# Two buffers refilled by halves, in place of three refilled whole, for the expert table of a PEER layer

## The chip, the cores and the metric

The kernel runs on one core of a Trainium2 chip. The metric is the device time of one execution in microseconds, as the median of several runs. The matrix engine is called PE (PEld for its weight loads), the vector engine DVE, the scalar engine ACT, GpSimd POOL, and the engine that issues plain transfers SP. "The slices" are the span cut into 40 equal parts.

## What is computed

One step of a one-layer decoder trunk over 288 tokens (256 prompt tokens and 8 times 4 sampled ones) of width 2048: an mLSTM and S5 mixer, then a PEER layer, a gated projection and a final norm. Only the PEER layer matters here. For each token it picks 8 x 16 of 16384 experts, weights them and sums their rows:

```python
def peer_ffn(c, w_q, keys, U, V):
    ...
    idx = e1 * PEER_KEYS + e2
    g = jax.nn.softmax(vs, axis=-1)
    ...
        ub = jnp.take(U, ib, axis=0)
        act = jax.nn.gelu(jnp.einsum('thkd,td->thk', ub, xb).astype(f32)) * gb
        vb = jnp.take(V, ib, axis=0)
        return jnp.einsum('thk,thkd->td', act.astype(V.dtype), vb).astype(c.dtype)
```

V (`peer_v`) has 16384 rows of 2048 float32, 128 MB.

## The kernel before

The kernel gathers the rows of U that each token wants and takes the dot products. For the 256 prompt tokens it then doesn't gather V: it scatters the weights of each token into a dense matrix `dense` (128 x 2 x 128 x 128: partition a, token group i, b, token t) and multiplies all of V by it. V is seen as `v_v`, (a b) d -> a b d, so that tile b holds the rows a * 128 + b for the 128 partitions a: each partition reads one row of 8 KB, and the rows of neighbouring partitions lie 1 MB apart.

**A tile.** There are 128 tiles (`PK`) of 128 x 2048 float32, 1 MB each. float32 accuracy is had from float32r matmuls by splitting both sides in a high and a low part. For each half `hf` of 1024 columns of a tile, ACT copies the loaded half into `vh[:, hf, :]` (L1452) and DVE subtracts this from the loaded half to give the low part, `vl[n][:, hf, :]` (L1615). ACT and DVE also split the weights, one tile ahead (`gates_high` L1440, `gates_low` L1607). PE multiplies (weights high + weights low) x V high (L1298) and weights high x V low (L1303), 9 matmuls for half 0 and 12 for half 1, into eight banks of PSUM. The 512 columns that no bank has room for (token group 1, columns 0 to 511) are made otherwise: POOL gathers 128 `late_row` pieces of 256 KB (L1193), one per tile, three buffers deep, and DVE adds them (`late_add`, L1603).

**The buffers.** `ring` holds 128 x 2 x 4096 float32, 4 MB. Three quarters of it, `vn[0]` to `vn[2]`, are the buffers for V; `v_high` has the last quarter, 2 halves. The low part is written in place: `vl[n]` lies on `vn[n]`. So a buffer of V is in use from its load until PE is through with the low part of the tile's second half.

**The order.** SP issues one load per tile (L1132), for b from 3 on when `v_done` is at 2b - 4, which is when PE has finished tile b - 3. `v_done` counts halves finished by PE, `vh_done` halves copied by ACT, `vl_done` low halves made by DVE, `nat_row_in{n}` loads landed in buffer n. ACT waits for the load before half 0 and for `v_done` at 2b + hf - 1 before it writes `vh[:, hf]`. The first three loads go out before the stage, when the last gathered rows of U in these quarters have been read (`wait_row_read`); `rows[0]` to `rows[3]` of the gather of U are the four quarters of the ring. PE's loop has 6 tiles in a trip, 20 trips, with 2 tiles ahead and 6 behind it written out.

**Beside it.** The 32 sampled tokens are done by gathered rows: POOL gathers 64 rows of 1 MB in all (`sample_rows` L1201, two buffers `srow`), 32 of U for the dot products (`sample_dot`, tiles 1 to 64) and 32 of V for the sum (`sample_add` L1593, from tile 67 on), about one in two tiles, each worked off by DVE in two halves of 1024 columns. After the stage, the loads of `w_ple_gate` take the two `natural` buffers, the first 2 MB of the ring.

Of the kernel before, what the change touches and what calls it, by code (L numbers as in the profile page):

```python
# [30 lines left out]
D = 2048  # L31
# [76 lines left out]
def build(nc, ins, outs):  # L108
    ctx = ExitStack()
    with ctx:  # L110
# [100 lines left out]
        ds = bass.ds  # L211
# [895 lines left out]
        u_rows, v_rows = ins["peer_u"][0], ins["peer_v"][0]  # L1107
        v_v = v_rows.rearrange("(a b) d -> a b d", b=PK)
        vh = alias("v_high", ring_at + 16384, 2, 1024)
        vn = [ring[:, 0, 0:D], ring[:, 0, D:2 * D], ring[:, 1, D:2 * D]]  # L1110
        vl = [alias(f"v_low{n}", ring_at + at, 2, 1024) for n, at in enumerate((0, 8192, 16384 + 8192))]
        otok = wk(19700, 2, D)
        DG = 512
        vb = [low[:, KD * T + 2 * D:KD * T + 2 * D + DG], wk(O_OH + 2048, 1, DG)[:, 0, :]]
# [11 lines left out]
        def sp_peer(sp):  # L1126

            sp.wait_ge(sem("q_used"), 4 * KD)
            sp.dma_start(keyn, ins["peer_keys"][0].rearrange("h c k d -> k (h c) d")).then_inc(sem("key_in"), 16)

            def v_in(b, n):
                sp.dma_start(vn[n], v_v[:, b, :].rearrange("a b d -> a (b d)") if not isinstance(b, int) else v_v[:, b, :]  # L1132
                             ).then_inc(sem(f"nat_row_in{n}"), 16)

            for n, r in enumerate((0, 1, 3)):
                wait_row_read(sp, NG - 1 - (NG - 1 - r) % NR)
                v_in(n, n)
            with sp.Fori(1, PK // 3) as i:
                for n in range(3):
                    sp.wait_ge(sem("v_done"), i * 6 + (2 * n - 4))  # L1140
                    v_in(ds(i * 3 + n, 1), n)
            for b in range(PK // 3 * 3, PK):
                sp.wait_ge(sem("v_done"), 2 * b - 4)
                v_in(b, b % 3)

        def pool_peer(pool):

# [71 lines left out]
        def pe_peer(pe):  # L1219
            pe.wait_ge(sem("key_in"), 16)  # L1220
            for g in range(2):
                for j in range(4):
                    h = 4 * g + j
                    m = pe.transpose(ps[g][:, j * P:(j + 1) * P], keyn[:, 2 * h:2 * h + 2, :].rearrange("p a b -> p (a b)"),
                                     ident[:])
                m.then_inc(sem("key_done"), 1)
            pe.wait_ge(sem("key_copied"), 2)
            pe.wait_ge(sem("tile_freed"), sum(TRIPLE["wq"]))

            for i in range(3):  # L1230
                for g in range(2):
                    if i == 2:
                        pe.wait_ge(sem("ffn_copied"), 2)
                        pe.wait_ge(sem("scr_copied"), 2 * g + 2)
                    for j in range(4):
                        for c in range(2):
                            at = slice(64 * c, 64 * c + 64)
                            lhs = qpT[at, 4 * g + j, i * P:(i + 1) * P] if i < 2 else flat(qS[at, 4 * g + j])
                            m = pe.matmul(ps[(4 if i == 1 else 0) + 2 * g + c][:, j * P:(j + 1) * P], lhs,
                                          keyT[64 * c:64 * c + 64, 4 * g + j, :], start=True, stop=True)  # L1240
                            if j == 3:
                                m.then_inc(sem("scr_done"), 1)

            def tokens(bank, of):

                for k in range(KD):
                    at = bank + k // 4
                    out = ps[at][:, (k % 4) * P:(k % 4 + 1) * P]
                    c_h, c_l = of(k)
                    pe.matmul(out, c_h, identr, start=True, stop=False)  # L1250
                    m = pe.matmul(out, c_l, identr, start=False, stop=True)
                    if k % 4 == 3:
                        m.then_inc(sem("c_done"), 1)

            pe.wait_ge(sem("ffn_copied"), 1)
            pe.wait_ge(sem("scr_copied"), 16)
            tokens(0, lambda k: (ffn_h[:, k, 0:P], ffn_l[:, k, 0:P]))
            pe.wait_ge(sem("ffn_copied"), 4)
            tokens(4, lambda k: (flat(fs_h[:, k]), flat(fs_l[:, k])))
            pe.wait_ge(sem("cs_copied"), 8)  # L1260
            tokens(4, lambda k: (ffn_h[:, k, P:2 * P], ffn_l[:, k, P:2 * P]))

            def spread(g):
                s = g % 2
                if g < 32:
                    pe.wait_ge(sem("oh_act"), g + 1)
                else:
                    pe.wait_ge(sem("oh_pool"), g - 31)
                    pe.wait_ge(sem("oh_dve"), g - 31)
                if g >= 2:  # L1270
                    pe.wait_ge(sem("g_copied"), g - 1)
                for j in range(4):
                    m = pe.matmul(ps[2 + s][:, j * P:(j + 1) * P], ohA[s][:, j, :], ohB[s][:, j, :], start=True, stop=True)  # L1273
                m.then_inc(sem("g_done"), 1)

            for i in range(2):
                pe.wait_ge(sem("val_ready"), i + 1)
                pe.wait_ge(sem("dot_done"), by_dve[P * (i + 1)])
                for q in range(3):
                    a = e12[:, q, COLS[i]] if q < 2 else val[:, COLS[i]]  # L1280
                    m = pe.transpose(ps[i][:, q * P:(q + 1) * P], a, ident[:])  # L1281
                m.then_inc(sem("ex3_done"), 1)
                for g in range(32 * i, 32 * i + 32):
                    spread(g)


            pe.wait_ge(sem("g_copied"), 64)

            def tile(b, slot, n, first, last):
                for hf in range(2):  # L1290
                    pe.wait_ge(sem("vh_done"), b * 2 + (hf + 1))
                    if hf == 0:
                        pe.wait_ge(sem("al_done"), b + 1)
                    for i in range(2):
                        a_h, a_l = (a[:, slot, i * P:(i + 1) * P] for a in (act_h, act_l))
                        for a in (a_h, a_l):
                            for c in range(i * (1 - hf), 2):
                                pe.matmul(ps[4 * i + 2 * hf + c], a, vh[:, hf, 512 * c:512 * c + 512],  # L1298
                                          start=first and a is a_h, stop=False)
                    pe.wait_ge(sem("vl_done"), b * 2 + (hf + 1))  # L1300
                    for i in range(2):
                        for c in range(i * (1 - hf), 2):
                            m = pe.matmul(ps[4 * i + 2 * hf + c], act_h[:, slot, i * P:(i + 1) * P],  # L1303
                                          vl[n][:, hf, 512 * c:512 * c + 512], start=False, stop=last)
                    m.then_inc(sem("v_done"), 1)

            for b in range(2):
                tile(b, b, b, b == 0, False)
            with pe.Fori(0, (PK - 2) // 6 - 1) as i:
                for j in range(2, 8):  # L1310
                    tile(i * 6 + j, j % 2, j % 3, False, False)
            for b in range(PK - 6, PK):
                tile(b, b % 2, b % 3, False, b == PK - 1)

            pe.wait_ge(sem("s_used"), 2 * NS_)
            for k in range(KD):
                c = k // 4
                pe.wait_ge(sem("o_copied0"), c + 1)
                pe.wait_ge(sem("o_copied1"), c + 1)
                if k % 4 >= 2:  # L1320
                    pe.wait_ge(sem("pv_added"), k - 1)
                bank = ps[c + 4 * (k % 2)]
                for i in range(2):
                    pe.transpose(bank[:, i * P:(i + 1) * P], otok[:, i, k * P:(k + 1) * P], ident[:])  # L1324
                pe.matmul(bank[:, TP:T], acc[:, k * P:(k + 1) * P], sel, start=True, stop=True).then_inc(sem("turned"), 1)

        def act_peer(act, o):
# [115 lines left out]
            for b in range(PK):  # L1443
# [2 lines left out]
                    o.do(act.activation(val[:, COLS[2]], val[:, COLS[2]], ACT.Gelu_apprx_tanh), sem("act_gates"))  # L1446
                for hf in range(2):
                    if hf == 0:
                        act.wait_ge(sem(f"nat_row_in{b % 3}"), 16 * (b // 3 + 2))
                    if b >= 1:  # L1450
                        act.wait_ge(sem("v_done"), 2 * b + hf - 1)
                    o.do(act.copy(vh[:, hf, :], vn[b % 3][:, 1024 * hf:1024 * hf + 1024]), sem("vh_done"))  # L1452
                if b + 1 < PK:
                    gates_high(b + 1)
            act.wait_ge(sem("v_done"), 2 * PK)
# [3 lines left out]
        def dve_peer(v, o):  # L1459
# [152 lines left out]
            for b in range(PK):  # L1612
                for hf in range(2):
                    v.wait_ge(sem("vh_done"), 2 * b + hf + 1)
                    o.do(v.tensor_tensor(vl[b % 3][:, hf, :], vn[b % 3][:, 1024 * hf:1024 * hf + 1024],  # L1615
                                         vh[:, hf, :].bitcast(F32), ALU.subtract), sem("vl_done"))
                if b + 1 < PK:
                    gates_low(b + 1)
# [559 lines left out]
```

## Time and profile before

| | |
|---|---|
| median of 3 runs | 2284.85 us |
| lowest and highest | 2280.79 and 2289.6 us |
| the profiled execution's own time | 2284.85 us |
| its span in the profile | 2283.0 us |
| mean granted clock of PE | 0.816 |
| busy over the span | PE 69%, DVE 80%, ACT 38%, POOL 37% |
| mean DMA traffic | 271 GB/s |
| loads of `peer_v` by SP | 128 of 1 MB, 7.9 us to landing (median) |

Busy shares are means over stages that have different limits. The change touches only the stage over V, from about 1460 to 2104 us, so this stretch is to be read by itself. In a timeline row, the number behind the start is the duration, and the bracket says how long the engine stood idle before it and what ended the wait; rows of like instructions that follow each other are merged (x3).

### The profile page before, as it was taken

What the parts mean: (1) busy time and instruction counts of PE and PEld (TensorE: products, weight loads), DVE (VectorE), ACT (ScalarE), POOL (GpSimd) and SP (SyncE); (2) the same over time, 40 slices, a digit from 0 to 9 for tenths busy, and PEclk for the clock granted to TensorE, in tenths of its full rate; (3) what the DMA queues carried; (4) which work ended last, traced back from release to release, by engine and by line L of the source; (5) the groups of instructions that cost most, each with busy time, mean ns of one, the idle gap of its engine ahead of it and who ended that gap; (6) DMA issues with size and microseconds to landing.
All of it is one profiled execution on the core that took longest, in us unless ns stands there. A gap on an engine that the chain in (4) does not pass through costs nothing. (4 is left out here: it accounts for less than half of the span.)

```text
span 2283.0 us, 24585 instructions
## 1 busy us (share of the span) xinstructions
PE 1582.1 (69%) x8027; PEld 1308.3 (57%) x8027; DVE 1822.5 (80%) x2819; ACT 871.0 (38%) x1500; POOL 834.8 (37%) x593
## 2 busy tenths in 40 slices
PE   8999999888978000000222223799999999999897
PEld 6777777668978000000121122677778777777796
DVE  4587873476665999998899985699999999998566
ACT  3200003212345122122777782444444444444443
POOL 0000000000000688887777776743444444442000
PEclk9999999778988555555555556999999999999898
DMA  7234433344543999999999993399999999998263
GB/s 207 82 111 147 140 118 127 100 148 146 162 112 108 411 422 419 409 422 393 397 420 404 421 422 165 121 364 370 371 368 377 361 368 361 376 367 288 87 166 97
DMA packets 238876, 619.56 MB, mean 271 GB/s; under 512 B 26388, under 2 KB 172436, under 8 KB 180628
## 3 DMA queue, kind: packets, MB, share of 16 engines
q0 software_dynamic: 56320, 369.13, 39.9%
q1 hardware_dynamic: 182484, 249.61, 32.8%
q8 instruction: 28, 0.46, 0.1%
q14 instruction: 44, 0.36, 0.0%
HBM read 606.56 MB, written 12.13 MB: 271 GB/s over the span
## 5 line engine op out<-in xcount | busy, mean ns | idle before, releaser
L1452 ACT CAST v_high<-ring 128x1024 fp32r<-128x1024 f32 x256 | 268.8, 1053 | 332.2 <-DMA ring<-in_peer_v 190.5
L1615 DVE TENSOR_TENSOR v_low<-ring,v_high 128x1024 fp32r<-128x1024 f32 x256 | 309.7, 1222 | 23.3 <-ACT v_high L1452 19.2
L264 PE MATMUL ps<-low,ring 128*128 128x288 f32 x1280 | 313.6, 408 | 4.4 <-DMA ring<-in_w_in 3.4
L1298 PE MATMUL ps<-v_high,act_h 128*128 128x512 f32 x896 | 293.7, 397 | 5.4 <-ACT v_high L1452 5.0
L1298 PE MATMUL ps<-v_high,act_l 128*128 128x512 f32 x896 | 292.3, 396 | 0.0
L264 PEld LDWEIGHTS ps<-low,ring 128*128 128x128 f32 x1280 | 244.3, 191 | 72.6 <-issue 5.0
L1154 POOL DMA_INDIRECT ring<-in_peer_u,work x128 | 124.4, 972 | 428.2 <-DVE work L1519 372.3
L1273 PE MATMUL ps<-work 128*128 128x128 f32 x512 | 105.0, 369 | 233.9 <-ACT work L1402 213.2
L1281 PE MATMUL ps<-ident,work 128*128 128x128 f32 x6 | 1.8, 440 | 377.4 <-DVE work L1537 377.4
L1303 PE MATMUL ps<-v_low,act_h 128*128 128x512 f32 x896 | 253.5, 399 | 3.5 <-DVE v_low L1615 3.4
L1473 DVE CUSTOM_DVE_ANT_0 ring<-ring,ps 128x2048 f32<-128x2048 f32 x100 | 227.2, 2277 | 23.3 <-DMA ring<-in_peer_u,work 22.7
L1273 PEld LDWEIGHTS ps<-work 128*128 128x128 f32 x512 | 89.5, 264 | 249.6 <-ACT work L1402 222.8
L1281 PEld LDWEIGHTS ps<-ident,work 128*128 128x128 f32 x6 | 1.0, 212 | 377.9 <-DVE work L1537 377.9
L1298 PEld LDWEIGHTS ps<-v_high,act_h 128*128 128x128 f32 x896 | 166.8, 189 | 52.3 <-issue 13.2
L1303 PEld LDWEIGHTS ps<-v_low,act_h 128*128 128x128 f32 x896 | 166.5, 189 | 50.5 <-DVE v_low L1615 12.6
L1298 PEld LDWEIGHTS ps<-v_high,act_l 128*128 128x128 f32 x896 | 168.8, 188 | 39.8
L451 DVE TENSOR_TENSOR part_l<-ring,part_h 128x512 fp32r<-128x512 f32 x160 | 108.2, 690 | 95.2 <-ACT part_h L435 94.7
L1473 DVE CUSTOM_DVE_ANT_0 work<-work,ps 128x2048 f32<-128x2048 f32 x71 | 161.3, 2276 | 20.3 <-DMA work<-in_peer_u,work 20.0
L435 ACT CAST part_h<-ring 128x512 fp32r<-128x512 f32 x160 | 98.5, 621 | 144.3 <-PE ps L397 140.9
L1174 POOL TENSOR_TENSOR ring<-ring,work 128x2048 f32<-128x2048 f32 x28 | 127.3, 4546 | 18.2 <-DMA ring<-in_peer_u,work 16.1
L1865 POOL COPY ring<-work 128x1024 f32<-128x1024 f32 x2 | 2.0, 1031 | 352.8 <-ACT work L2031 352.8
L1370 ACT ACTIVATE ring<-ring 128x2048 f32<-128x2048 f32 x28 | 53.4, 1908 | 187.0 <-POOL ring L1174 187.0
(415 smaller groups left out, 3653.8 us busy)
## 6 DMA issues: line engine op xcount, KB each, us to landing
ring<-in_peer_v SPq DMA_DIRECT2D x128, 1024.0 KB, 7.9
ring<-in_w_in SPq DMA_DIRECT2D x20, 2048.0 KB, 8.3
ring<-in_w_out SPq DMA_DIRECT2D x16, 1024.0 KB, 5.8
ring<-in_w_ple_gate SPq DMA_DIRECT2D x16, 1024.0 KB, 5.8
out<-work SPq DMA_DIRECT2D x37, 256.0 KB, 3.1
work<-in_state_mlstm_C SPq DMA_DIRECT2D x32, 256.0 KB, 4.6
ring<-in_peer_w_q SPq DMA_DIRECT2D x8, 1024.0 KB, 5.4
ring<-in_w_glu SPq DMA_DIRECT2D x4, 1024.0 KB, 5.2
```

The source lines that it names most:

```text
L264: m = pe.matmul(ps[2 * s + c][:, 0:T], ring[:, s, k * WB + c * P:k * WB + (c + 1) * P], rhs[:, k, :], start=(k == 0), stop=(k == kt - 1))
L435: o.do(act.copy(part_h[:, q, :], natural[s][:, 512 * k:512 * k + 512]), sem("high_done"))
L451: o.do(v.tensor_tensor(part_l[:, q, :], src, part_h[:, q, :].bitcast(F32), ALU.subtract), sem("low_done"))
L1154: pool.indirect_dma_start(rows[n % NR], None, u_rows, bass.IndirectOffsetOnAxis(ap=idx[:, n:n + 1], axis=0)).then_inc(sem(f"g_in{n % NR}") ...
L1174: pool.tensor_tensor(rows[k % NR], rows[k % NR], ctok[k // P], ALU.mult).then_inc(sem("prod_ready"), 1)
L1273: m = pe.matmul(ps[2 + s][:, j * P:(j + 1) * P], ohA[s][:, j, :], ohB[s][:, j, :], start=True, stop=True)
L1298: pe.matmul(ps[4 * i + 2 * hf + c], a, vh[:, hf, 512 * c:512 * c + 512], start=first and a is a_h, stop=False)
L1303: m = pe.matmul(ps[4 * i + 2 * hf + c], act_h[:, slot, i * P:(i + 1) * P], vl[n][:, hf, 512 * c:512 * c + 512], start=False, stop=last)
L1370: o.do(act.activation(row, row, ACT.Copy, accum_out=val[:, k:k + 1]), sem("pool_sum"))
L1452: o.do(act.copy(vh[:, hf, :], vn[b % 3][:, 1024 * hf:1024 * hf + 1024]), sem("vh_done"))
L1473: o.do(v.tensor_tensor_reduce(rows[k % NR], rows[k % NR], cT[k // P], 1.0, 0.0, ALU.mult, ALU.add, val[:, k:k + 1]), sem("dot_done"))
L1615: o.do(v.tensor_tensor(vl[b % 3][:, hf, :], vn[b % 3][:, 1024 * hf:1024 * hf + 1024], vh[:, hf, :].bitcast(F32), ALU.subtract), sem("vl_do ...
```

## The change

V has two buffers of 1 MB, the `natural` ones, and each is loaded by two transfers of 512 KB, one per half of 1024 columns, so that a partition's piece is 4 KB. The low part goes to a buffer of its own, `vl`, of two halves, in the quarter of the ring that was the third buffer. A half of tile b is loaded when `vl_done` is at 2b + h - 3, that is when DVE has made the low part of the same half of tile b - 2. ACT waits for each half by itself. PE's loop has 2 tiles in a trip, 62 trips, with two tiles written out ahead and two behind.

```diff
-        vn = [ring[:, 0, 0:D], ring[:, 0, D:2 * D], ring[:, 1, D:2 * D]]
-        vl = [alias(f"v_low{n}", ring_at + at, 2, 1024) for n, at in enumerate((0, 8192, 16384 + 8192))]
+        vl = alias("v_low", ring_at + 16384 + 8192, 2, 1024)
...
-            def v_in(b, n):
-                sp.dma_start(vn[n], v_v[:, b, :].rearrange("a b d -> a (b d)") if not isinstance(b, int) else v_v[:, b, :]
-                             ).then_inc(sem(f"nat_row_in{n}"), 16)
-
-            for n, r in enumerate((0, 1, 3)):
-                wait_row_read(sp, NG - 1 - (NG - 1 - r) % NR)
-                v_in(n, n)
-            with sp.Fori(1, PK // 3) as i:
-                for n in range(3):
-                    sp.wait_ge(sem("v_done"), i * 6 + (2 * n - 4))
-                    v_in(ds(i * 3 + n, 1), n)
-            for b in range(PK // 3 * 3, PK):
-                sp.wait_ge(sem("v_done"), 2 * b - 4)
-                v_in(b, b % 3)
+            def half_in(b, s, h):
+
+                sp.dma_start(natural[s][:, 1024 * h:1024 * h + 1024], b[..., 1024 * h:1024 * h + 1024]).then_inc(
+                    sem(f"nat_row_in{s}" if h == 0 else f"nat_half_in{s}"), 16)
+
+            for s in range(2):
+                wait_row_read(sp, NG - 1 - (NG - 1 - s) % NR)
+                for h in range(2):
+                    half_in(v_v[:, s, :], s, h)
+            with sp.Fori(1, PK // 2) as i:
+                for s in range(2):
+                    for h in range(2):
+                        sp.wait_ge(sem("vl_done"), i * 4 + (2 * s + h - 3))
+                        half_in(v_v[:, ds(i * 2 + s, 1), :].rearrange("a b d -> a (b d)"), s, h)
...
-                                          vl[n][:, hf, 512 * c:512 * c + 512], start=False, stop=last)
+                                          vl[:, hf, 512 * c:512 * c + 512], start=False, stop=last)
...
-            for b in range(2):
-                tile(b, b, b, b == 0, False)
-            with pe.Fori(0, (PK - 2) // 6 - 1) as i:
-                for j in range(2, 8):
-                    tile(i * 6 + j, j % 2, j % 3, False, False)
-            for b in range(PK - 6, PK):
-                tile(b, b % 2, b % 3, False, b == PK - 1)
+            tile(0, 0, True, False)
+            tile(1, 1, False, False)
+            with pe.Fori(1, PK // 2 - 1) as i:
+                tile(i * 2, 0, False, False)
+                tile(i * 2 + 1, 1, False, False)
+            tile(PK - 2, 0, False, False)
+            tile(PK - 1, 1, False, True)
...
-                        act.wait_ge(sem(f"nat_row_in{b % 3}"), 16 * (b // 3 + 2))
+                        act.wait_ge(sem(f"nat_row_in{b % 2}"), 16 * (b // 2 + 2))
+                    else:
+                        act.wait_ge(sem(f"nat_half_in{b % 2}"), 16 * (b // 2 + 1))
...
-                    o.do(v.tensor_tensor(vl[b % 3][:, hf, :], vn[b % 3][:, 1024 * hf:1024 * hf + 1024],
+                    o.do(v.tensor_tensor(vl[:, hf, :], natural[b % 2][:, 1024 * hf:1024 * hf + 1024],
```

## Rows read from the trace of the kernel before

**Rows 1.** The page's slices of 57 us: DMA busy in tenths, and GB/s.
```profile
DMA  7234433344543999999999993399999999998263
GB/s 207 82 111 147 140 118 127 100 148 146 162 112 108 411 422 419 409 422 393 397 420 404 421 422 165 121 364 370 371 368 377 361 368 361 376 367 288 87 166 97
```

**Rows 2.** Windows of 50 us: us; busy (instructions) of each engine; PE clock, DMA, GB/s.
```profile
core 0: us, PE busy (x) PEld busy (x) DVE busy (x) ACT busy (x) POOL busy (x), PEclk, DMA share, GB/s
...
1650.00:1700.00 50.00, 49.62 (x212) 39.14 (x212) 46.25 (x61) 23.98 (x30) 20.72 (x15) 1.00 0.97 369
1700.00:1750.00 50.00, 50.00 (x216) 40.26 (x215) 46.81 (x63) 24.10 (x30) 20.18 (x15) 1.00 0.97 375
1750.00:1800.00 50.00, 50.00 (x216) 40.16 (x215) 44.97 (x60) 25.26 (x32) 19.52 (x15) 1.00 0.97 375
```

**Rows 3.** The page's groups: busy us, mean ns of one | idle before, releaser.
```profile
L1452 ACT CAST v_high<-ring 128x1024 fp32r<-128x1024 f32 x256 | 268.8, 1053 | 332.2 <-DMA ring<-in_peer_v 190.5
L1615 DVE TENSOR_TENSOR v_low<-ring,v_high 128x1024 fp32r<-128x1024 f32 x256 | 309.7, 1222 | 23.3 <-ACT v_high L1452 19.2
```

**Rows 4.** Timeline of one tile, 1612.7 to 1619.1: start us, us, what.
```profile
1612.75 0.42 PEld L1298 LDWEIGHTS ps<-v_high,act_h 128*128 128x128 f32 x2
1612.89 1.22 DVE L1615 TENSOR_TENSOR v_low<-ring,v_high 128x1024 fp32r<-128x1024 f32 x1
...
1614.26 1.23 DVE L1615 TENSOR_TENSOR v_low<-ring,v_high 128x1024 fp32r<-128x1024 f32 x1 [0.15 <-ACT v_high L1452]
1614.38 0.86 PE L1303 MATMUL ps<-v_low,act_h 128*128 128x512 f32 x3
...
1615.32 1.05 ACT L1452 CAST v_high<-ring 128x1024 fp32r<-128x1024 f32 x1 [0.79 <-PE ps L1303]
...
1616.93 1.10 PE L1303 MATMUL ps<-v_low,act_h 128*128 128x512 f32 x4
...
1617.63 0.42 PEld L1298 LDWEIGHTS ps<-v_high,act_h 128*128 128x128 f32 x2
1617.77 1.22 DVE L1615 TENSOR_TENSOR v_low<-ring,v_high 128x1024 fp32r<-128x1024 f32 x1
...
1618.06 1.06 ACT L1452 CAST v_high<-ring 128x1024 fp32r<-128x1024 f32 x1 [1.69 <-PE ps L1303]
...
1619.05 0.63 PEld L1303 LDWEIGHTS ps<-v_low,act_h 128*128 128x128 f32 x3
```

**Rows 5.** Timeline of PEld over the stage: weight loads with idle time ahead.
```profile
1488.35 0.30 PEld L1298 LDWEIGHTS ps<-v_high,act_h 128*128 128x128 f32 x2 [1.08 <-issue]
...
1787.15 0.54 PEld L1303 LDWEIGHTS ps<-v_low,act_h 128*128 128x128 f32 x3 [0.36 <-DVE v_low L1615]
...
1903.54 0.54 PEld L1303 LDWEIGHTS ps<-v_low,act_h 128*128 128x128 f32 x3 [2.49 <-DVE v_low L1615]
...
2099.06 0.30 PEld L1298 LDWEIGHTS ps<-v_high,act_h 128*128 128x128 f32 x2 [0.73 <-ACT v_high L1452]
```

**Rows 6.** The tensor `in_peer_v`, its loads by SP, from issue to landing.
```profile
DMA to landing us min/median/max: 4.4/8.0/12.1
```

**Rows 7.** Timeline of SP, 1700 to 1730: the first of the merged loads.
```profile
1702.87 24.84 SPq L1132 DMA_DIRECT2D ring<-in_peer_v  x6
```

**Rows 8.** DMA queues, 1704 to 1705, then 1705 to 1706: packets, MB, share.
```profile
q1 hardware_dynamic: 2, 0.01, 2.0%
...
q1 hardware_dynamic: 15, 0.12, 62.6%
```

**Rows 9.** DMA queues, 1377 to 1379: V beside gathers of U, 8 KB pieces.
```profile
DMA packets 104, 0.84 MB, mean 418 GB/s; under 512 B 2, under 2 KB 2, under 8 KB 2
...
q1 hardware_dynamic: 52, 0.43, 51.1%
q0 software_dynamic: 52, 0.41, 49.1%
```

**Rows 10.** DMA queues, 1707 to 1708: V beside `late_row` pieces of 2 KB.
```profile
q1 hardware_dynamic: 35, 0.29, 68.0%
q0 software_dynamic: 35, 0.14, 37.4%
```

**Rows 11.** DMA queues, 120 to 200: loads of `w_in` in 1 KB pieces alone.
```profile
q1 hardware_dynamic: 10320, 10.49, 42.1%
```

More of the change, by code:

```diff
@@ L1287, in pe_peer, with tile @@
             pe.wait_ge(sem("g_copied"), 64)
-            def tile(b, slot, n, first, last):
+            def tile(b, slot, first, last):
                 for hf in range(2):
@@ L1448, in act_peer @@
                     if hf == 0:
-                        act.wait_ge(sem(f"nat_row_in{b % 3}"), 16 * (b // 3 + 2))
+                        act.wait_ge(sem(f"nat_row_in{b % 2}"), 16 * (b // 2 + 2))
+                    else:
+                        act.wait_ge(sem(f"nat_half_in{b % 2}"), 16 * (b // 2 + 1))
                     if b >= 1:
                         act.wait_ge(sem("v_done"), 2 * b + hf - 1)
-                    o.do(act.copy(vh[:, hf, :], vn[b % 3][:, 1024 * hf:1024 * hf + 1024]), sem("vh_done"))
+                    o.do(act.copy(vh[:, hf, :], natural[b % 2][:, 1024 * hf:1024 * hf + 1024]), sem("vh_done"))
                 if b + 1 < PK:
```

## The prediction

> **What bounds the kernel now.** I read the page first, to find where the changed lines run. They are the last long stage, from 1460 to 2104 us, in which 128 tiles of the expert table `peer_v` are multiplied into the tokens. There the DMA engines are full, but at 360 to 377 GB/s, where an earlier stage of gathers shows 420 and more [rows 1]. Second, the busy time by windows: PE is at 49.6 to 50.0 us of 50 in the middle of the stage, DVE at 45 to 47, ACT near 24, and the DMA share is 0.97 [rows 2]. So three things are nearly full at once, and I had to see which one ends last.
>
> Third, one tile in order of time [rows 4]. PE begins the tile at 1612.75 and the next at 1617.63: 4.88 us for 21 matmuls, without a gap. I take the tile's start as 0. DVE makes the low half 0 from 0.14 to 1.36 and the low half 1 from 1.51 to 2.74. PE ends half 0 at 2.49 and half 1 at 5.28. ACT starts its copy of the next tile's half 0 at 2.57, just behind PE's end of half 0, and the copy of half 1 at 5.31, just behind PE's end of half 1. DVE's next low half 0 ends at 6.24 (1617.77 plus 1.22) and PE wants it at 6.30 (1619.05). So DVE is 0.06 us ahead there, and nothing to speak of is free on it.
>
> Fourth, the weight loads of PE, which show when PE stood still [rows 5]. Over the stage 25 rows, the first at 1488.35 and the last at 2099.06, show PE waiting for the high half at the start of a tile; they sum to 11.9 us. Each follows a `v_high` copy that had itself waited for the transfer. Another 29 rows, 12.6 us in all, wait for the low half; 27 of them are 0.15 to 0.65 us and begin at 1787, where DVE's `sample_add` is at hand or near. The array makes part of such a gap good. The balance confirms it: first to last matmul is 642.8 us, 128 tiles at 4.88 are 624.6, so all stalls together are worth 18.2 us, 0.8% of the span. The whole supply of V can give at most about 12 of them.
>
> **What the change does to the supply of V.** Every duration of ACT and DVE stays: the same 256 copies of 1053 ns and 256 subtractions of 1222 ns over 1024 columns [rows 3]. The subtraction now writes another place than it reads; I cost that at nothing, since the length of the stream is the same. The single `v_low` buffer adds no wait: DVE may write half h of tile b once the copy of that half is there, and that copy already waited until PE had used half h of tile b-1. PE's loop has 62 trips of two tiles in place of 20 of six: the 25 late starts of tiles [rows 5] don't follow the 20 trip ends, so 0, with 0.1 us for each of 42 more trips (4 us) as the upper bound.
>
> What changes is when a transfer starts and when it must be there.
>
> Before: the buffer of tile b is free when PE is through with the tile, at 5.28; the load of tile b+3 goes out then. PE starts tile b+3 at 3 x 4.88 = 14.64, and the copy has to begin 1.17 us ahead (1.05 copy, 0.12 signal), at 13.47. That is a window of 8.2 us for 1 MB. From issue to landing these loads take 4.4 us at the least, 8.0 median, 12.1 at the most [rows 6]. A median of 8.0 in a window of 8.2 explains why 25 tiles in 128 are late.
>
> After: half 0 is free when DVE has made its low part, at 1.36, and half 1 at 2.74. Half 0 of tile b+2 must be there at 9.76 - 1.17 = 8.59 (window 7.2 us for 512 KB). Half 1 is wanted when ACT can take it, at 5.31 + 4.88 = 10.19; later than that pushes DVE, which has nothing free, so I treat it as hard (window 7.45 us). The kernel holds 2 MB of V instead of 3, but gives each half back 3 to 4 us earlier.
>
> How long does a half take? The load issued at 1702.87 [rows 7] moved nearly nothing in 1704 to 1705 and 0.12 MB in 1705 to 1706 [rows 8]: its first bytes flow about 2.4 us behind the issue. After that the rate depends on the gathers of POOL on the other queue (one 256 KB `late_row` per tile and a 1 MB sample row every second tile). Alone the engines move 0.42 MB per us. With both queues full of 8 KB packets each queue gets half, 0.43 and 0.41 MB in 2 us [rows 9]. Against 2 KB packets, 35 packets of V pass beside 35 of the other and V has 0.29 MB of 0.43 [rows 10]. So turns go by packets.
>
> The Trainium skill says the same (DMA: Bandwidth & Descriptors, Queues, rings and completion order: an engine goes round its queues a packet at a time), and the trace agrees with its 35 to 35 packets.
>
> V's packets fall from 8 KB to 4 KB, so beside a sample row V gets a third, not a half: 0.14 MB per us, 3.75 us for a half; the sample's 1 MB is then through in the same 3.75 us. The worst ordinary tile: half 0 flows from 1.36 + 2.4 = 3.8 to 7.5, landing about 8.0 with 0.5 for completion (my estimate), against 8.59. Half 1 follows beside 2 KB packets at two thirds of the rate, 1.9 us, and lands at about 9.9 against 10.19. Best: 1.25 us each, landing at 5.6 and 6.9. The same sum for before: 5.28 + 2.4 = 7.7, a whole MB at half rate 5.0, completion 0.5: 13.2 against 13.47; at best 10.7. So the worst tile has 0.3 us to spare before and 0.3 to 0.6 after, the easier ones gain 0.2 to 0.5 us of room. I expect fewer late tiles, not none: I take half of the 11.9 us, -6.
>
> **Edits that cost.** Small packets cost DMA time: an 8 KB packet takes 32 us / 104 = 308 ns of an engine [rows 9], a 1 KB one 0.421 x 80 x 16 / 10320 = 52 ns [rows 11]; the line between them gives 162 for 4 KB, so 16 ns per row and, with 8 rows per engine, 0.13 us per tile of DMA time on 0.97 x 4.88 = 4.73. It still fits under 4.88, by a hair, so 0 in the sum; if it doesn't fit, at most 5 us. One tile less is loaded ahead of the stage: 1 MB more in it beside the first burst of gathers, 1 us. The second issue on SP lies in SP's waits. In sum -6 + 1 = -5, with 0 and -14 as the ends of the supply term. The profiled execution took 2284.85 us (span 2283.0), which is also the median of the three runs, so the prediction is 2280.
>
> **Rivals.** (a) The turns by packets hurt more than I think. If a sample row and `late_row` packets overlap both halves of one tile, half 1 lands 0.5 to 1.1 us late, DVE passes it on to its next low half 0, and PE waits. At 0.4 to 0.6 us in 62 pairs of tiles that is 25 to 37 us, less the 12 of before: +13 to +25, about 2303. It decides as soon as V gets less than 1 MB in 10.19 - 0.5 - 3.8 = 5.9 us behind its start, 178 GB/s. For it: the sample rows are in flight nearly always and the room is 0.3 us. Against: they are through sooner when they get two thirds.
> (b) The DMA engines become the bound through smaller packets and twice the completions: the share goes from 0.97 to 1 and tiles take 4.93 to 5.10 us everywhere. 128 of them are 631 to 653 us against 642.8 now, so -12 to +10, mostly no change to be seen; at its upper end 2295. For: share 0.97. Against: single microseconds of this stage move 0.43 MB [rows 10], and PE's pace wants only 0.375 [rows 2].
> (c) V is never late again and the gathers, with their larger share, are earlier too, so that also the longest waits for the low half (2.49 us at 1903, behind a late sample row [rows 5]) go: -12 to -16, about 2270.
> (d) Nothing happens: PE's 4.88 us is the floor and late tiles are as many as before: 2285.
>
> **How the numbers follow.** Forecast and (d), which end alike within 11 us of before: 0.45 and 0.15. (a) 0.18, (b) 0.09, (c) 0.13. The change that a measurement of this kernel can tell is about 0.5%, 11 us. Faster by more: (c), and little of the forecast, 0.16. Slower by more: (a) and a third of (b), 0.21. Same: 0.63. The likeliest one's own range is 2272 to 2289. The full one runs from (c), 2269, to the upper half of (a), 2303.
>
> **What would show it.** ACT's waits for `in_peer_v` shrink in total and the 25 late starts of tiles fall to 10 to 15; the stage ends 3 to 9 us earlier from its first matmul; loads of 512 KB land in 4.5 to 6.5 us; DMA share 0.97 to 0.99; PE's full tiles still take 4.88 us. I am wrong if PE's waits for the low half grow in step with the sample rows (a), if full tiles take over 4.9 us (b), or if a half loaded from rows 1 MB apart in HBM moves much slower than a whole row, of which before shows nothing.

## The result, and the profile after

The changed kernel takes 2317.44 us (median of 4 runs, 2315.51 to 2325.18) against 2282.82 us (4 runs) for the one before: 1.0153 times the time, 95% interval 1.0120 to 1.0187, so 1.5% slower. The profiled execution has a span of 2315.5 us. I had forecast 2280 and a range of 2269 to 2303.

All of the difference is in the stage over V. From its first matmul to its last it takes 680.3 us (1461.2 to 2141.5) where it took 642.8. Up to 1461 the two executions agree within 1 us, and behind the stage the changed one is 4.8 us shorter, which has nothing to do with the change (see the end).

The windows of the stage, in answer to [rows 2], show PE with 1.3 to 2.4 us of gaps in 50, and less traffic at nearly the same DMA share:

```profile
1650.00:1700.00 50.00, 47.64 (x198) 36.21 (x197) 43.04 (x57) 22.27 (x28) 21.54 (x15) 1.00 0.95 353
1700.00:1750.00 50.00, 47.60 (x201) 36.81 (x200) 43.41 (x57) 22.34 (x29) 18.15 (x14) 1.00 0.96 350
1750.00:1800.00 50.00, 48.66 (x203) 37.16 (x202) 43.83 (x59) 23.80 (x30) 20.99 (x15) 1.00 0.93 339
```

The page's groups, in answer to [rows 3]. The work has not changed (1052 and 1223 ns), the idle time before it has: DVE now waits 58.6 us for ACT's copies, 19.2 before. ACT's own total of waits for V hardly moved (190.5 to 198.2), because most of that total was never on the path; it is not the number to read.

```profile
L1453 ACT CAST v_high<-ring 128x1024 fp32r<-128x1024 f32 x256 | 269.1, 1052 | 369.8 <-DMA ring<-in_peer_v 198.2
L1616 DVE TENSOR_TENSOR v_low<-ring,v_high 128x1024 fp32r<-128x1024 f32 x256 | 309.2, 1223 | 60.2 <-ACT v_high L1453 58.6
```

The path shows it. In the page's chain that ended last, the loads of V had 3% of the span and now have 14%, the largest part of any line:

```profile
DMA ring<-in_peer_v 14%; DVE v_low L1616 5%; ACT v_high L1453 3%; POOL work L1162 2%; PE ps L1297 2%; PE ps L1302 2%; PE ps L395 2%; PE ps L397 1%; PE ps L396 1%; DVE work L1604 1%; DVE low L1594 1%; PE ps L1686 1%; DVE low L1582 1%; DVE act_l L1608 0%; PE ps L224 0%
```

PE's weight loads, in answer to [rows 5]: 51 waits for the high half, 36.2 us in all (25 and 11.9 before), and 52 for the low half, 34.3 us (29 and 12.6). One late tile shows the pattern: the tile begins late because half 0 was late, PE waits again 2.2 us on because half 1 was late too, and a tile later for DVE's low half, which the late half 1 had pushed:

```profile
1740.86 0.30 PEld L1297 LDWEIGHTS ps<-v_high,act_h 128*128 128x128 f32 x2 [1.52 <-issue]
1743.03 0.30 PEld L1297 LDWEIGHTS ps<-v_high,act_h 128*128 128x128 f32 x2 [0.25 <-ACT v_high L1453]
1747.79 0.53 PEld L1302 LDWEIGHTS ps<-v_low,act_h 128*128 128x128 f32 x3 [0.74 <-DVE v_low L1616]
```

The loads, in answer to [rows 6]: half the bytes, and not much less time from issue to landing. That view counted POOL's gathers from V as well as SP's loads. For SP's loads alone the kernel before has 5.8, 7.9 and 12.1 us, and the changed kernel:

```profile
DMA to landing us min/median/max: 5.0/6.7/12.0
```

The cause of that tile, in answer to [rows 8] to [rows 10]. SP issued its two halves at 1731.02 and 1732.57; they landed 8.7 and 9.3 us later. The timeline of ACT shows both copies waiting for them, and the DMA queues in 1734 to 1735, 1735 to 1736 and 1736 to 1737 (packets, MB, share) show what was in the way:

```profile
1739.69 1.04 ACT L1453 CAST v_high<-ring 128x1024 fp32r<-128x1024 f32 x1 [3.36 <-DMA ring<-in_peer_v]
1741.93 1.05 ACT L1453 CAST v_high<-ring 128x1024 fp32r<-128x1024 f32 x1 [1.20 <-DMA ring<-in_peer_v]
```

```profile
q0 software_dynamic: 23, 0.18, 53.6%
q1 hardware_dynamic: 51, 0.16, 52.2%
...
q0 software_dynamic: 44, 0.33, 81.6%
q1 hardware_dynamic: 7, 0.03, 7.0%
...
q0 software_dynamic: 41, 0.34, 80.8%
q1 hardware_dynamic: 20, 0.08, 20.0%
```

For two microseconds with two halves of V pending, the sampled row (8 KB packets) moved 0.33 and 0.34 MB and V 0.03 and 0.08. I had reckoned with a third for V, 0.14. Of 58 halves issued from 1600 to 1750 us, 20 took longer than the time that they had (11 of the first halves over 7.2 us, 9 of the second over 7.45), the slowest 9.3; most come in pairs, at the beat of the sampled rows. In the kernel before, the 30 whole loads of the same stretch took 6.4 to 8.8 us in a window of 8.2.

### The profile page after: what moved, and what is told of

Its sections match the earlier page's. It is cut to its first block and busy times, and to the rows that moved or that the text cites. A ratio compares the mean times of both kernels' runs of the same rounds, so it can differ in the third digit from the quotient of the medians.

```text
span 2315.5 us, 25341 instructions
## 1 busy us (share of the span) xinstructions
PE 1590.7 (69%) x8027; PEld 1301.0 (56%) x8027; DVE 1821.1 (79%) x2819; ACT 870.9 (38%) x1500; POOL 840.2 (36%) x593
## 5 line engine op out<-in xcount | busy, mean ns | idle before, releaser
L1453 ACT CAST v_high<-ring 128x1024 fp32r<-128x1024 f32 x256 | 269.1, 1052 | 369.8 <-DMA ring<-in_peer_v 198.2
L1616 DVE TENSOR_TENSOR v_low<-ring,v_high 128x1024 fp32r<-128x1024 f32 x256 | 309.2, 1223 | 60.2 <-ACT v_high L1453 58.6
L1302 PEld LDWEIGHTS ps<-v_low,act_h 128*128 128x128 f32 x896 | 164.6, 189 | 70.3 <-DVE v_low L1616 34.3
```

What stands on the lines that cost most here:

```text
L1453: o.do(act.copy(vh[:, hf, :], natural[b % 2][:, 1024 * hf:1024 * hf + 1024]), sem("vh_done"))
L1616: o.do(v.tensor_tensor(vl[:, hf, :], natural[b % 2][:, 1024 * hf:1024 * hf + 1024], vh[:, hf, :].bitcast(F32), ALU.subtract), sem("vl_done"))
```

## The experiments

After the result I had two theories. L: the window from issue to need is too short; a load's latency hardly shrinks with its size, and 7.2 us is 1 us less than the 8.2 that was barely enough. P: the 4 KB pieces cost V its share beside the gathers. Ratios are to the kernel before, which was timed again beside each set of runs (2285.5 to 2287.0 us), with their 95% intervals.

**e1: three buffers, half loads, old issue time.** The old layout and the old window, only the pieces differ:

```diff
-                    sp.wait_ge(sem("v_done"), i * 6 + (2 * n - 4))
-                    v_in(ds(i * 3 + n, 1), n)
+                    for h in range(2):
+                        sp.wait_ge(sem("v_done"), i * 6 + (2 * n - 4))
+                        half_in(ds(i * 3 + n, 1), n, h)
...
```

> Three whole buffers as before, both halves of a tile (4 KB pieces) issued where the kernel before issues its one load, and ACT waits for both. Theory P (the 4 KB pieces cost V its share beside the gathers, or DMA time): the slowdown comes back here, 2300 to 2325 us, with 1 MB landing later than 8.0 us behind its issue. Theory L (the look-ahead is too short: a load has 7.2 us, where 8.2 us was barely enough, and its latency is mostly fixed or spent behind gathers): as before, 2278 to 2290 us.

Measured: 2292.93 us, ratio 1.0033 (1.0006 to 1.0060). So the 4 KB pieces by themselves are worth 0.3% of the 1.5%; P's 2300 to 2325 was too much, and L's "as before" a little too little. PE's waits for the high half rise from 11.9 to 27.8 us, the stage from 642.8 to 653.9.

**e2: three buffers, each half as early as its place is free.** As e1, but half h waits for `v_done` at 2b + h - 5, and ACT waits for each half by itself:

```diff
-                        sp.wait_ge(sem("v_done"), i * 6 + (2 * n - 4))
+                        sp.wait_ge(sem("v_done"), i * 6 + (2 * n + h - 5))
...
```

> Three buffers in place, each half loaded by itself as soon as PE is through with the same half three tiles earlier; windows of 11.0 us (half 0) and 9.8 us (half 1) from issue to need. Theory L: no tile waits for its transfer any more, 12 us less than before, 2268 to 2275 us. Theory P: the longer windows and the poorer share cancel, 2280 to 2300 us.

Measured: 2274.45 us (10 runs), ratio 0.9954 (0.9935 to 0.9973), faster than both kernels and as L said. No wait for the high half is left, and up to 1750 us PE is busy without a gap. The windows (columns as in [rows 2]):

```profile
1500.00:1750.00 250.00, 250.00 (x1075) 200.93 (x1074) 234.68 (x308) 122.81 (x153) 103.65 (x77) 1.00 1.00 376
1750.00:2050.00 300.00, 296.36 (x1251) 232.40 (x1251) 279.07 (x309) 143.54 (x180) 132.79 (x90) 1.00 0.98 366
```

Here too a load of SP takes 6.9 us (median; 9.1 at most between 1500 and 2050 us), and none is in the way: the pieces are the same 4 KB ones as in the slow kernel, and the windows are 11.0 and 9.8 us for 7.2 and 7.45. Small pieces don't keep the DMA engines from 376 GB/s either.

**e3: two buffers, whole loads.** After the change, but the tile comes in one load, issued at `vl_done` of half 1:

```diff
-                    for h in range(2):
-                        sp.wait_ge(sem("vl_done"), i * 4 + (2 * s + h - 3))
-                        half_in(v_v[:, ds(i * 2 + s, 1), :].rearrange("a b d -> a (b d)"), s, h)
+                    sp.wait_ge(sem("vl_done"), i * 4 + (2 * n - 2))
+                    v_in(ds(i * 2 + n, 1), n)
...
```

> Two buffers and a separate low part, as after the change, but the tile is loaded whole (8 KB pieces) when DVE has made the low part of half 1. Window from 2.74 to 8.59 us of the tile's clock, 5.9 us, where 1 MB took 8.0 us. Theory L: nearly every tile is late by about 2 us, 2480 to 2560 us. Theory P: 8 KB pieces give V its share back and the load flows faster than 8.0 us; no worse than after the change, 2300 to 2330 us.

Measured: 2378.60 us, ratio 1.0418 (1.0379 to 1.0457). The old 8 KB pieces don't save it: with a window of 5.9 us it is 61 us worse than the changed kernel. Its window is shorter as well, so it doesn't weigh P by itself; e1 does. L had the direction, but 100 us too much: when the tiles are late the DMA engines have slack (0.85 to 0.89) and a load lands in 7.0 us (median), not 7.9. PE's granted clock was 0.95 and 0.98 in the two parts of this stage, where every other run has 1.00, so a part of the 91 us that the stage grew by may be the clock's; the waits for the high half grew by 85.

V gets as little beside a sampled row here, with pieces of 8 KB. SP issued a whole load at 1578.35, which came in at 1586.5, and all its loads before had landed. In 1581 to 1582, 2.7 us behind the issue, the sampled row had nearly everything; in the next microsecond V moved 0.30 MB.

```profile
q0 software_dynamic: 49, 0.38, 91.5%
q1 hardware_dynamic: 2, 0.02, 5.3%
```

**e4: half 1 on ACT's own queue.** After the change; ACT issues half 1 of tile b+1 behind its copy of half 0 of tile b:

```diff
+                    if hf == 0 and b >= 1 and b + 1 < PK:
+                        act.wait_ge(sem("vl_done"), 2 * b)
+                        act.dma_start(natural[(b + 1) % 2][:, 1024:2048], v_v[:, b + 1, 1024:2048]).then_inc(
+                            sem(f"nat_half_in{(b + 1) % 2}"), 16)
...
```

> After the change, with half 1 of each tile issued by ACT on its own DMA queue behind its copy of half 0 of the tile before (from about 3.7 us of the tile's clock, where SP issued at 2.8). V now has two of three queues. Theory P (turns between queues): V gets more beside the gathers, 2285 to 2305 us. Theory L: half 1 has 1 us less of its window and no more look-ahead, 2315 to 2345 us.

Measured: 2338.62 us, ratio 1.0242 (1.0206 to 1.0277). A second queue for V doesn't help. It is 21 us slower than the changed kernel; I put that down to the issue, 1 us later and later still when ACT itself waits for a load, which no run tests apart from the queue.

**e5: the old layout with the new issue times.** Three buffers in place as in e2, but a half of tile b+3 goes out only when DVE has made the low part of the same half of tile b+1 (the line written out for the last tiles likewise):

```diff
-                        sp.wait_ge(sem("v_done"), i * 6 + (2 * n + h - 5))
+                        sp.wait_ge(sem("vl_done"), i * 6 + (2 * n + h - 3))
...
```

> Three buffers in place and halves as in the fast version of the first set, but each half of tile b+3 goes out only when DVE has made the low part of the same half of tile b+1. That is the issue time of the changed kernel shifted by one tile with its buffer: a window of 7.2 and 7.45 us, with three buffers and the low part in place. Theory L (the window from issue to need is all that counts): as after the change, 2308 to 2322 us. Rival: the layout (two buffers, a low part of its own, PE's short loop) costs by itself: near the kernel before, 2275 to 2292 us.

Measured: 2323.48 us, ratio 1.0162 (1.0134 to 1.0191), the same slowdown as the changed kernel's 1.0153 within both intervals. Layout, separate low part and PE's shorter loop cost nothing that can be seen. Against e2 this is one expression in SP's wait, and 49 us: with the same pieces and the same layout, the issue time makes the difference.

**e6 and e7: without the sampled rows.** The changed kernel and the one before, each leaving out 62 of the 64 gathers of sampled rows. The dot products' first operand is changed as well, so that the stale rows stay finite; the sampled tokens' output is not the reference's.

```diff
                 if n >= 2:
-                    pool.wait_ge(sem("s_used"), n - 1)
+                    return
...
```

> After the change, leaving out 62 of the 64 gathers of sampled rows (DVE's work on the rows stays, on stale rows; the sampled tokens' result is not the reference's). If the gathers of 1 MB are what holds the halves up beyond 7.2 us, PE has no waits for V: stage of 625 to 635 us, total 2262 to 2275 us. If a half needs 7 us by itself, the time stays above 2300 us.

> The kernel before with the same gathers left out (and the same stale rows). No late tiles in either theory: 2260 to 2275 us, and the difference to the changed kernel without these gathers is under 5 us if the gathers are the cause, 30 us or more if they are not.

Measured: 2274.68 us, ratio 0.9941 (0.9921 to 0.9961), and 2278.95 us, ratio 0.9966 (0.9953 to 0.9979). Stages 637.4 and 635.5 us; both are a few us longer than I had said for the stage of e6 and the total of e7. The changed kernel has no wait for the high half left and is no slower than the other. So the short window does harm only together with the gathers of sampled rows. Size has little to do with the landing here: SP's halves of 512 KB land in 5.7 us (median), the whole loads of 1 MB in 6.0. Their windows, e6 first, give the price of small pieces at equal traffic: a DMA share of 0.84 and 0.82 for 0.78 and 0.75.

```profile
1500.00:1750.00 250.00, 250.00 (x1073) 200.63 (x1073) 234.54 (x308) 122.89 (x153) 82.72 (x51) 1.00 0.84 268
1750.00:2050.00 300.00, 297.04 (x1255) 232.90 (x1254) 280.39 (x310) 143.61 (x180) 107.52 (x60) 1.00 0.82 261
```

```profile
1500.00:1750.00 250.00, 249.92 (x1073) 201.02 (x1072) 234.35 (x307) 122.83 (x153) 82.82 (x51) 1.00 0.78 268
1750.00:2050.00 300.00, 297.43 (x1262) 234.47 (x1261) 281.73 (x311) 144.63 (x181) 107.49 (x60) 1.00 0.75 262
```

**e8: without any gathers.** e6, leaving out all but three `late_row` gathers too (results not the reference's).

> After the change, leaving out the gathers of sampled rows and of the late rows too (all but the first of each; results not the reference's). V has the DMA engines to itself: this shows what a half of 512 KB takes from issue to landing alone. My estimate from 1.25 us of data, 2.4 us ahead of the first byte and 0.5 behind: 4.2 us. Time near that without the sampled rows alone, within 5 us.

Measured: 2276.78 us, ratio 0.9942 (0.9920 to 0.9963). From the tensor `in_peer_v`, issue to landing:

```profile
DMA to landing us min/median/max: 4.0/4.8/12.2
```

A half alone takes 4.8 us, not 4.2. For SP's loads alone it is 4.8 as well, with the late rows (e6) 5.7 and with both gathers 6.7.

**e9 to e11: the sampled rows in two gathers of 4 KB pieces.** The edit, made to the changed kernel, to the one before and to e2 (the indices of the halves are 2e and 2e + 1, made by two more DVE instructions):

```diff
-                pool.indirect_dma_start(srow[n % 2], None, (u_rows, v_rows)[n // NS_],
-                                        bass.IndirectOffsetOnAxis(ap=idx[:, NG + n % NS_:NG + n % NS_ + 1], axis=0)).then_inc(
-                    sem(f"s_in{n % 2}"), 16)
+                src = (u_rows, v_rows)[n // NS_].rearrange("e (c d) -> (e c) d", d=HC)
+                for h in range(2):
+                    pool.indirect_dma_start(srow[n % 2][:, HC * h:HC * h + HC], None, src,
+                                            bass.IndirectOffsetOnAxis(ap=(idx[:, NG:NG + NS_], odd)[h][:, n % NS_:n % NS_ + 1], axis=0)).then_inc(
+                        sem(f"s_in{n % 2}" if h == 0 else f"s_half{n % 2}"), 16)
...
```

> After the change, with each sampled row gathered in two transfers of 512 KB (4 KB pieces) one behind the other, in place of one of 1 MB; the same bytes, one more issue on POOL. If V's share depends on the size of what the gathers move per turn (P), the halves of V now meet pieces of their own size: 2285 to 2305 us. If only the bytes that the gathers put in the way and the window of 7.2 us count (L): 2308 to 2325 us.

> The kernel before with the same edit. P: V's 8 KB pieces get two thirds beside 4 KB ones, its late tiles go: 2270 to 2278 us. L: 2278 to 2292 us.

> The fastest so far (three buffers in place, halves issued early) with the same edit: its PE has no waits for V up to 1750 us, so nothing is left for either theory: 2270 to 2280 us.

Measured: 2301.96 us, ratio 1.0066 (1.0043 to 1.0090); 2282.04 us, ratio 0.9986 (0.9966 to 1.0005); 2275.61 us, ratio 0.9956 (0.9938 to 0.9974). So the form of the gathers counts, within the short window: the same bytes in smaller pieces take away about half of the slowdown (1.0153 to 1.0066; the stage 680.3 to 661.9 us, in the fastest of the eight executions). That was P's forecast, but it is not what P said at first, that V's own small pieces cost it its share: in e9 these stay, and the gathers' change. The waits for the high half fall from 36.2 to 9.5 us, those for the low half rise from 34.3 to 43.4; why they rise was not looked into. Where the window is 8.2 us the effect can't be told from none, and where it is 10 us there is nothing to gain. Whether it is the size of the piece or of the whole transfer (1 MB to 512 KB) that counts was not separated. The windows of e9, to be held against the first of the changed kernel (PE 238.73 of 250 us at 349 GB/s):

```profile
1500.00:1750.00 250.00, 246.09 (x1033) 191.76 (x1032) 224.59 (x295) 118.07 (x148) 133.81 (x99) 1.00 0.98 362
```

Put side by side, by the window for half 0:

| kernel | window us | stage us | PE's waits for the high half |
|---|---|---|---|
| e2 | 11.0 | 637.7 | 0 |
| before | 8.2 | 642.8 | 25, 11.9 us |
| e1 (4 KB pieces) | 8.2 | 653.9 | 43, 27.8 us |
| after | 7.2 | 680.3 | 51, 36.2 us |
| e5 (old layout) | 7.2 | 684.1 | 53, 40.0 us |
| e9 (sampled rows in 4 KB pieces) | 7.2 | 661.9 | 26, 9.5 us |
| e6 (hardly any sampled rows) | 7.2 | 637.4 | 0 |
| e3 (whole loads) | 5.9 | 734.2 | 62, 97.0 us |

## Why the prediction was wrong

- **What bounds the stage: right.** PE's 4.88 us per tile, the DVE without slack and the late loads of V were the three things that mattered. Where V is never late (e2, e6, e8) or hardly ever (e7, three waits), PE stands at 249.9 to 250.0 us of the 250 from 1500 to 1750.
- **The windows, 8.2 before and 7.2 and 7.45 after: right.** e5, with these windows in the old layout, has the changed kernel's time; e2, with the same 4 KB pieces and longer windows, doesn't.
- **How long a half takes: this step failed.** "The worst ordinary tile: half 0 flows from 1.36 + 2.4 = 3.8 to 7.5, landing about 8.0" is 6.6 us from issue, for the worst. Measured, 6.7 is the median and 9.3 the worst from 1600 to 1750 us. Two terms were wrong. The part that doesn't depend on size was too small: a half alone takes 4.8 us (e8), not 4.2 (no run shows the 0.5 for completion by itself). And V's share beside a sampled row was too large: 0.03 and 0.08 MB per us where I looked, not 0.14. Its 4 KB pieces are hardly the reason, for e3's of 8 KB had 0.02. I took equal turns from a stretch of 2 us in which both queues moved 8 KB packets [rows 9], and turns by single packets from one with 2 KB packets [rows 10], and put them together for a case that neither shows. The row that should have warned me is [rows 8]: there I read V's missing first bytes as dead time behind its issue, when in 1704 to 1705 the other queue was moving 0.42 MB, nearly all of it a sampled row. How much of that time is dead and how much is waiting behind the gather, these rows don't tell. The waiting doesn't shrink with the load: 1 MB at 0.42 MB per us holds the engines for about 2.4 us (my estimate), and 5.7 us (e6) and 2.4 are more than the 7.2 that a half had.
- **The comparison of spare room failed with it.** I gave the changed kernel 0.3 to 0.6 us and the one before 0.3. A half beside a sampled row takes as long as a whole tile (up to 9.3 against 8.8 us), so by the windows the room at the worst load went from about -0.6 to -2.1.
- **The term -6 for the supply** was +37.5 in the stage. Its best end, -14, was out of reach too: e7, with V hardly ever short, has a stage 7.3 us shorter than before. What is left there are waits for DVE's low half, 38 of them, 13.6 us; I had added up PE's idle times as if all of each could be had.
- **Rival (a)** named the mechanism, its handing-on from half 1 to DVE's low half and the place; at +13 to +25 it was under-priced, and at 0.18 under-weighted. The rule of the Trainium skill on turns (DMA: Bandwidth & Descriptors, Queues, rings and completion order) says that an engine drains a packet of several descriptors before it switches. I used its word packet for one row, of 8 or 4 KB. V's 0.03 MB beside 0.33 fits a burst longer than one such row; no run here shows how long, nor why the same two queues shared evenly in [rows 9].
- **Small packets**: 0.13 us per tile from the line through 1 KB and 8 KB. e6 against e7 gives 0.06 x 4.88 = 0.3 us. In e1 all that the smaller pieces do together is worth 0.3% of the time.
- **The layout, the trips of PE's loop, the MB not loaded ahead: right at nothing** (e5).

## What to carry over

When the buffers of a stream are cut, compare the time from a buffer's release to the next need of it with the slowest landing that the trace shows beside the other traffic, not with bytes over a rate: halving a load here took 7.9 us to 6.7 and no further. Giving up a buffer for an earlier release made that window shorter here, 8.2 to 7.2 us, and lost; the best of both was to keep three buffers and release them by halves (e2, -0.5%). And where a load is late by a beat of two tiles, look for what else is issued in that beat; cutting that transfer into smaller pieces may be cheaper than deeper buffers.

## What the runs showed of the hardware that I had not expected

- Latency from issue to landing on the plain queue: 4.8 us (medians of SP's loads) for 512 KB alone, 5.7 beside gathers of 256 KB, 6.7 with gathers of 1 MB too; 1 MB took 6.0 and 7.9 in the latter two.
- A gather of 1 MB in 8 KB pieces left 4 KB pieces of the other queue 0.03 MB in a microsecond, and 8 KB pieces 0.02 (e3).
- The stretch behind the stage, which is the same in all kernels, took 168 to 179 us in the thirteen profiled executions. Before, it took 178.8 us at a granted clock of 0.87 of full speed, after the change 174.0 us at 0.91, in e2 170.1 us at 0.94. In single traces this is nearly as large as the gain of e2, so for that gain the stage (5.1 us) and the ten timed runs count, not the difference of two spans. What moves the clock there stays open.
